# Strassen's products for three more projections, roots spread by TensorE, and S5 preparation in smaller steps

**Trace summary.** How to read it: one execution, slowest core, us unless ns; L and a number is a source line. 1 busy time by engine, 2 the same in 40 slices (tenths; PEclk the granted TensorE clock), 3 DMA queues, 4 the chain that set the end, 5 groups by cost and what they waited for, 6 DMA issues and landing times.

```text
span 1514.3 us, 23934 instructions
## 1 busy us (share of the span) xinstructions
PE 1483.1 (98%) x9302; PEld 1320.1 (87%) x9302; DVE 924.7 (61%) x2519; ACT 457.8 (30%) x1176; POOL 423.6 (28%) x456
## 2 busy tenths in 40 slices
PE   9999999999999999899999999999999999999997
PEld 7888888888778899799998888888887888999997
DVE  3968984595675246688536549618847742564434
ACT  2114444642343122210011352444524421222001
POOL 0002820021220026365420047000213200376642
PEclk9999999999999999899999999999999999999999
DMA  9533423496476459344464434234954844555541
GB/s 269 159 112 112 142 84 112 114 288 209 131 217 208 143 170 209 112 140 165 150 214 142 131 118 142 89 106 136 321 166 133 257 158 158 157 168 167 167 168 57
DMA packets 294453, 242.28 MB, mean 160 GB/s; under 512 B 31966, under 2 KB 292942, under 8 KB 293982
## 3 DMA queue, kind: packets, MB, share of 16 engines
q1 hardware_dynamic: 209392, 200.46, 42.0%
q10 hardware_dynamic: 84948, 40.29, 9.9%
HBM read 219.87 MB, written 21.12 MB: 159 GB/s over the span
## 4 chain that ended last, share of the span: by engine, by line
PE 80%; DVE 14%; ACT 2%; ACTq 1%; issue 1%; DMA 1%; POOL 0%; DVEq 0%
PE psum L629 46%; PE psum L957 24%; PE psum L653 2%; ACT arena L998 2%; PE psum L708 1%; PE psum L710 1%; DVE arena L1767 1%; PE psum L597 1%; PE psum L707 1%; DVE arena L1849 1%; PE psum L873 1%; DVE arena L1718 1%; DVE arena L1650 1%; DVE arena L1639 1%; PE psum L691 1%
## 5 line engine op out<-in xcount | busy, mean ns | idle before, releaser
L629 PE MATMUL psum<-arena 128*128 128x264 f32 x3840 | 872.9, 387 | 2.0 <-ACT arena L998 2.0
L629 PEld LDWEIGHTS psum<-arena 128*128 128x128 f32 x3840 | 725.9, 190 | 134.8 <-ACT arena L998 3.3
L957 PE MATMUL psum<-arena 128*128 128x132 f32 x3584 | 409.1, 276 | 0.2 <-ACT arena L998 0.2
L957 PEld LDWEIGHTS psum<-arena 128*128 128x128 f32 x3584 | 408.0, 190 | 0.5 <-issue 0.3
L998 ACT ACTIVATE arena<-psum 128x264 f32<-128x264 f32 (+13 forms) x532 | 202.2, 403 | 542.3 <-PE psum L629 260.6
L2279 POOL TENSOR_TENSOR arena<-arena 128x512 f32<-128x512 f32 x64 | 110.8, 1731 | 276.1 <-DVE arena L1665 276.1
L998 ACT ACTIVATE arena<-arena 128x128 f32<-128x128 f32 (+2 forms) x297 | 107.4, 436 | 112.1 <-DVE arena L2046 45.7
L2234 POOL PARTITION_BROADCAST arena<-arena x32 | 43.1, 1348 | 306.0 <-DMA arena<-sample_rows 204.5
L1849 DVE SCALAR_TENSOR_TENSOR arena<-arena 128x128 f32<-128x128 f32 x256 | 84.6, 402 | 21.5 <-ACT arena L998 19.7
L1665 DVE TENSOR_TENSOR arena<-arena 128x512 f32<-128x512 f32 x64 | 53.4, 835 | 51.8 <-PE psum L957 51.4
L2283 POOL TENSOR_TENSOR arena<-arena 128x512 f32<-128x512 f32 x64 | 83.6, 1306 | 0.0
(11 more groups left out here) (268 smaller groups left out, 1360.3 us busy)
## 6 DMA issues: line engine op xcount, KB each, us to landing
arena<-in_w_in SPq DMA_DIRECT2D x80, 1024.0 KB, 5.2
arena<-in_w_mlp_up SPq DMA_DIRECT2D x32, 1024.0 KB, 5.4
arena<-in_w_mlp_down SPq DMA_DIRECT2D x32, 1024.0 KB, 5.1
arena<-in_w_s_out SPq DMA_DIRECT2D x16, 1024.0 KB, 5.6
arena<-in_state_ret ACTq DMA_DIRECT2D x16, 512.0 KB, 7.3
out_new_ret_s<-arena ACTq DMA_DIRECT2D x16, 512.0 KB, 7.6
arena<-in_state_ssd ACTq DMA_DIRECT2D x16, 512.0 KB, 5.2
arena<-in_w_ret_out SPq DMA_DIRECT2D x8, 1024.0 KB, 5.2
```

What stands on the lines that cost most here:

```text
L629: mm = pe.matmul(banks[b % 4][:, 0:TOK], ring[:, c, k, (b % 2) * P:(b % 2) * P + P], rhs[:, k, :], start=(k == 0), stop=(k == 7))
L957: mm = pe.matmul(product(i), left[:, k, :], right[:, k, :], start=opens and k == 0 and (up or i in OPENS_BANK), stop=closes and k == 3 and ...
```

**Old kernel.**

| quantity | value |
|---|---|
| measured time, median of 3 | 1513.47 us (1512.6 to 1514.92) |
| profiled execution: its own time, its span | 1516.13 us, 1514.3 us |
| TensorE (PE) busy | 1483.1 us, 98% of the span |
| VectorE (DVE), ScalarE (ACT), GpSimd (POOL) busy | 924.7, 457.8, 423.6 us |
| 128x264 matmuls of the units (L629), records | 3840 |
| 128x132 matmuls of the MLP (L957), records | 3584 |
| granted TensorE clock at 620 to 630 us, 630 to 640 us | 0.59, 0.72 |
| records of TensorE in three stretches of 10 us from 610 to 640 us | 86, 22, 67 (91 in the full stretches behind) |

**Reference program.**

```python
xn = rmsnorm(h, p['norm1_w'])
proj = xn @ p['w_in']
u, z, xbc, dt, q, k, v, g, gates = jnp.split(proj, split_at, axis=-1)
...
y_b = gated_group_rmsnorm(y_ssd, z, p['ssd_norm_w']).astype(dt_) @ p['w_ssd_out']
# gated_group_rmsnorm: yf = y * silu(z); each of 4 groups: yf * rsqrt(mean(yf * yf) + EPS); then * w
...
merged = gate[:, :, 0] * y_a + gate[:, :, 1] * y_b + gate[:, :, 2] * y_c
h = h + (merged @ p['w_out']).astype(dt_)
hn = rmsnorm(h, p['norm2_w'])
h = h + (jnp.square(jax.nn.relu(hn @ p['w_mlp_up'])) @ p['w_mlp_down']).astype(dt_)
```

**Modification.** Units z, ssdo and wo are computed as the MLP's chunks are, in four chunks of seven products of 132 columns. Token sums for z are formed by GpSimd during x1, those for ssdo and wo by VectorE. The four root rows of SSD's norm are spread over the partitions by four TensorE matmuls (a row group each) before gate1's block 6, where GpSimd broadcast them before; the matmul of the group means moves from block 5 to block 4. ScalarE's square root stays before its drain of block 6. Tables for the keys and for the expansion of heads are dropped, and the S5 preparation of layer 1 is cut into more steps.

```diff
+FAST = [{"z", "ssdo", "wo"}, {"z", "ssdo", "wo"}]
+                def fast_chunk(key, rhs, ts, opens=True, closes=True, alone=True, before=None, order=IN_ORDER):
...
+                    for i in order:
+                        left, right = operands[i]
+                        if opens and (i in OPENS_BANK if order == IN_ORDER else i in (M1, M2, M3, M5)):
+                            use_ended(pe, BANK_BEFORE[key][PRODUCT_PLACE[i][0]])
+                        if i == M6:
+                            pe.wait_ge(s2_ready, n + 1)
...
+                        for k in range(4):
+                            if before:
+                                before(i, k)
+                            mm = pe.matmul(product(i), left[:, k, :], right[:, k, :],
...
-                    unit("gate1", xn, before=lambda b: group_means("sn") if b == 5 else None)
-                    unit("ssdo", xc[:, :, 0:TOK], ready="ssd_norm")
-                    unit("wo", m_, ready="merged")
+                    def root_rows():
+
+                        layer_wait(pe, lyr, "roots", 2)
+                        for hh in range(4):
+                            o = open_fill(f"sr{hh}")
+                            close_fill(pe.matmul(o[:, 0:TOK], ident[32 * hh:32 * hh + 32, 32 * hh:32 * hh + 1].to_broadcast([32, P]), roots[32 * hh:32 * hh + 32, :],
+                                                 start=True, stop=True, tile_position=(32 * hh, 0)), f"sr{hh}")
+
+                    def in_gate1(b):
+                        if b == 4:
+                            group_means("sn")
+                        elif b == 6:
+                            root_rows()
...
+                    def first_wo(i, k):
+                        if i in (M1, M2):
+                            layer_wait(pe, lyr, "merged", 2 * k + i + 1)
+                        elif i == M6 and k % 2 == 0:
+                            layer_wait(pe, lyr, "t_m_ready", k // 2 + 1)
...
-                            elif n in (13, 16, 19, 23):
-                                s5_input_matrices((13, 16, 19, 23).index(n))
+                            elif n in (14, 18, 22, 25):
+                                s5_input_matrices((14, 18, 22, 25).index(n))
...
                     for n in range(UP_CHUNKS):
-                        if n > 0:
+                        if n > 0 and n != 10:
                             squared_relu(n - 1)
                         at_chunk(n)
+                        if n == 10:
+                            squared_relu(n - 1)
...
+                    weight_sums((lyr, "ssdo", 0))
                     drained(dve, "sn")
                     V.reciprocal(roots, roots).then_inc(s["roots"], 1)
+                    weight_sums((lyr, "ssdo", 1))
...
+                    for c in range(RING):
+                        q, at = GROUP[lyr, "ssdo", c], O_U + PAIR * c
+                        combine(q, CHUNK[lyr, "ssdo", c], at)
+                        weight_sums((lyr, "ssdo", c + 2) if c < 2 else (lyr, "wo", c - 2))
+                        unit_drained(dve, lyr, "gate1", 2 * c + 2)
+                        dve.wait_ge(combined, 3 * q + 3)
+                        chain.link(V.scalar_tensor_tensor(pair_at(O_U, c), pair_at(O_QK, c), 1.0, pair_at(O_U, c), ALU.add, ALU.mult))
+                        for k in (2 * c, 2 * c + 1):
+                            V.tensor_tensor(m_[:, k, :], m_[:, k, :], u[:, k, :], ALU.add).then_inc(s["merged"], 1)
+                        if c % 2:
+                            layer_wait(dve, lyr, "merged", 2 * c + 2)
+                            token_sums(m_, t_m, c // 2, s["t_m_ready"])
...
-                        elif n == 8:
-                            powers()
-                        elif n == 9:
+                        elif 7 <= n < 11:
+                            powers(n - 7)
+                        elif n == 11:
                             input_factors()
```

More of the change, by code:

```diff
@@ L81, in constant_table @@
             t[:, C_WEND + tb * RET_H + h] = gamma ** (SEQ - 1 - tb * P - row)
[L82 to L85, removed]
+    t[:, C_CAUSAL:C_CAUSAL + P] = causal[:, :P]
     t[:, C_EPS] = EPS
@@ L136 @@
 M1, M2, M6, M5, M7, M4, M3 = range(7)
+IN_ORDER = (M1, M2, M6, M5, M7, M4, M3)
+TOKEN_SUMS_LAST = (M1, M2, M3, M6, M5, M7, M4)
 PRODUCT_PLACE = {M1: (0, 0), M2: (1, 0), M6: (1, HALF), M5: (2, 0), M7: (2, HALF), M4: (3, HALF), M3: (3, 0)}
 OPENS_BANK, CLOSES_BANK = (M1, M2, M5, M4), (M1, M6, M7, M3)
[L139 to L144, removed]
+O_SQB = O_TX
@@ L158 @@
 LOADS_PER_LAYER = len(UNITS) + MLP_CHUNKS // RING
 DVE_UNITS = ["u", "wo"]
[L160 to L169, removed]
+FAST = [{"z", "ssdo", "wo"}, {"z", "ssdo", "wo"}]
+SUMS_ON_DVE = {"z", "ssdo", "wo", "mlp"}
+NOT_DRAINED = {"ssdo"}
+RAW, CHUNK, GROUP, DRAINED, BANK_BEFORE, SLOT_BEFORE, CHUNKS_IN_ORDER = {}, {}, {}, {}, {}, {}, []
@@ new lines, in count_uses, with new_chunk, banks_of_group @@
+def count_uses():
+    raw, drains = 0, {"act_drained": 0, "dve_drained": 0}
+    banks, slots, groups = [("x_drained", b + 5) for b in range(4)], [None] * RING, 0
+    def new_chunk(key):
+        CHUNK[key] = len(CHUNKS_IN_ORDER)
+        CHUNKS_IN_ORDER.append(key)
+        slots[key[2] % RING] = ("chunk_done", len(CHUNKS_IN_ORDER))
+    def banks_of_group(g):
+        return [("m1_kept", g + 1)] + [("combined", 3 * g + i) for i in (1, 2, 3)]
+    for lyr in range(DEPTH):
+        for name in UNITS:
+            eng = "dve_drained" if name in DVE_UNITS else "act_drained"
+            for c in range(RING):
+                SLOT_BEFORE[lyr, name, c] = slots[c]
+                if name in FAST[lyr]:
+                    new_chunk((lyr, name, c))
+                    GROUP[lyr, name, c], BANK_BEFORE[lyr, name, c] = groups, banks
+                    banks, groups = banks_of_group(groups), groups + 1
+                    if name not in NOT_DRAINED:
+                        drains[eng] += 1
+                        DRAINED[lyr, name, 2 * c] = DRAINED[lyr, name, 2 * c + 1] = (eng, drains[eng])
+                    continue
+                for b in (2 * c, 2 * c + 1):
+                    raw, drains[eng] = raw + 1, drains[eng] + 1
+                    RAW[lyr, name, b], DRAINED[lyr, name, b], BANK_BEFORE[lyr, name, b] = raw, (eng, drains[eng]), banks[b % 4]
+                    banks = [DRAINED[lyr, name, b] if i == b % 4 else x for i, x in enumerate(banks)]
+                slots[c] = ("proj_filled", raw)
+        for n in range(MLP_CHUNKS):
+            key = (lyr, "mlp", n)
+            SLOT_BEFORE[key] = slots[n % RING]
+            new_chunk(key)
+            GROUP[key] = groups
+            if n < UP_CHUNKS or n % RING == 0:
+                BANK_BEFORE[key] = banks
+            if n < UP_CHUNKS or n % RING == RING - 1:
+                banks, groups = banks_of_group(groups), groups + 1
+    return groups
@@ L172, in mixer_fills @@
+GROUPS = count_uses()
 def mixer_fills(lyr):
@@ L186, in mixer_fills @@
                                          + ([f"sa{m + 1}"] if m < 7 else []))] + ["sy7"]
-        + ["sn"]
+        + ["sn"] + [f"sr{i}" for i in range(4)]
         + ["sst0", "sst1", "n2"]
@@ L544, in prep, with tokens @@
+                def tokens(t):
+                    return [t[:, i, :, :] for i in range(4)]
                 def prep(lyr):
@@ L748, in s5_states_and_steps, with in_z, before @@
                         sample_rows()
[L750 to L755, removed]
+                    def in_z(c):
+                        def before(i, k):
+                            if k > 0:
+                                return
+                            if c == 0 and i == M6:
+                                layer_wait(pe, lyr, "t_xn_ready", 1)
+                            elif c == 0 and i == M5:
+                                s5_toeplitz(1)
+                            elif c == 2 and i == M5:
+                                s5_outputs(1)
+                        return before
+                    for c in range(RING):
+                        fast_chunk((lyr, "z", c), xn, tokens(t_x), before=in_z(c))
                     s5_states_and_steps()
@@ L891, in mixer, with first_ssdo @@
                     unit("gate2", xn)
-                    unit("gate1", xn, before=lambda b: group_means("sn") if b == 5 else None)
-                    unit("ssdo", xc[:, :, 0:TOK], ready="ssd_norm")
-                    unit("wo", m_, ready="merged")
+                    def root_rows():
[9 more added lines that the diff above has]
+                            root_rows()
+                    unit("gate1", xn, before=in_gate1)
+                    def first_ssdo(i, k):
+                        if i == M1:
+                            drained(pe, f"sr{k}")
+                        elif i == M6 and k % 2 == 0:
+                            layer_wait(pe, lyr, "t_xc_ready", k // 2 + 1)
+                    for c in range(RING):
```

(100 more changed lines are left out.)

418 lines of the change are left out of this document (190 added, 228 removed).

**Effect.** Change in run time: +2.9%.

The changed kernel takes 1556.03 us (1555.92 to 1562.45), the kernel before 1513.47 us: slower by 42.6 us, ratio 1.0294 with a 95% interval of 1.0252 to 1.0335. The profiled execution after has a span of 1554.0 us, 39.7 us longer than before. TensorE's busy time fell from 1483.1 to 1476.8 us, its share of the span from 98% to 95%.

The account below looks back on a forecast made before the run. TensorE, busy in 98% of the span, was taken to bound the kernel. Strassen units -19 us, preparation -11 and new waits, small matmuls and lower clock +24 sum to -6: 1507 us, range 1495 to 1518.

Parts of the forecast that it names:

- the preparation in smaller steps should end the wait of 7.1 us: First MLP: finer S5 preparation steps end TensorE's 7.1 us wait and the low clock behind it, giving back 11 us.
- The Strassen units: Units z, SSD out, last projection: each falls from 28.6 to 25.5 us on TensorE; two layers give back 19 us.
- The wait for the roots: Before gate1's block 6: TensorE waits for square root and reciprocal, about 4.4 us after block 5; two layers pay 9 us.
- The wait at the last projection: Last projection waits for SSD's last fold, two weight sums, gate and merge: about 4 us, 8 in two layers.
- Behind z and at the first MLP chunk: The first MLP chunk and the stretch behind z may add 4 us; the price behind z was called least sure.
- The prediction's own slower outcome, 1518 us: VectorE late at z and every boundary, TensorE's clock falling after each gap: some 10 us more; slower given 0.18.
- The lower clock: TensorE running at a lower clock after the new gaps: 1.5 us added.

**Why the prediction was wrong.**

The prediction named 1507 us; the change measured 1556.03. The main cause is the S5 preparation in the first MLP, a term that the prediction had with the wrong sign: a gain of 11 us was forecast, and that MLP grew from 227.0 to 254.2 us. With the preparation of before put back, the changed kernel took 1532.4 us; with nothing but TensorE's transposes of the S5 slices one chunk later, 1531.5 us. So of the 49 us between forecast and measurement some 35 are the preparation's (11 us of gain forecast, 23.6 us of loss measured). The other 14 are the rest's: without the preparation the prediction's terms come to 5 us of loss, and the run with the old preparation measured 19.3.

**The step that failed: "the preparation in smaller steps should end the wait of 7.1 us", and give back 11 us.** The change did end that wait. But the prediction put new waits in the first MLP at nothing: it read only how long the steps are, not where their end stands against their use. Before, a slice's last part is made in the step behind chunk 11, 14, 17 or 21, and TensorE transposes it ahead of chunk 13, 16, 19 or 23: a whole chunk, 6.4 us, lies between. In the change the last parts stand behind chunks 13, 17, 21 and 24, and the transposes ahead of 14, 18, 22 and 25, the very next ones. A step begins when its chunk has been folded, so TensorE has nothing left to run and waits for the whole step. TensorE is the engine that bounds the kernel, so each such wait goes into the time. The timeline of the changed kernel, 643 to 668 us, shows the first of the four:

```profile
650.55 1.02 DVE L1732 TENSOR_TENSOR arena<-arena 128x128 f32<-128x128 f32 x1
...
651.38 1.37 POOL L2471 TENSOR_TENSOR arena<-arena 128x528 f32<-128x528 f32 x1
651.50 1.40 DVE L1733 TENSOR_TENSOR arena<-arena 128x128 f32<-128x128 f32 x1
...
661.41 0.43 DVE L1803 TENSOR_TENSOR arena<-arena,psum 128x264 f32<-128x264 f32 x1
...
665.35 0.42 DVE L1740 TENSOR_TENSOR arena<-arena 128x256 f32<-128x256 f32 x1
...
665.83 2.39 PE L654 MATMUL psum<-arena 128*128 128x128 f32 x10 [9.88 <-DVE arena L1740]
```

Line 1803 ends a fold, lines 1732 to 1740 make one part of a slice, and line 654 is the transposes. VectorE closes its fold at 661.84 us, then makes the last two parts, and TensorE starts 0.06 us after them. Some of the 9.88 us is VectorE's lateness: the two parts of the step before ran from 650.55 to 658.9 us, held up beside GpSimd's sums. In all, TensorE waits 30.2 us for slice parts. That lost slack is the cause, and not VectorE's load from the Strassen units, is shown by two runs: the kernel before with its transposes one chunk earlier took 1542.9 us, 30.0 us more, and the kernel before with the change's preparation alone took 1533.1 us, with 30.6 us of the same waits. The gain of 11 us that the prediction expected exists: with the parts spread further and a chunk of slack kept, the kernel before takes 1504.5 us, 10.8 us less than without.

The smaller steps did not end the wait of 7.1 us by themselves, as far as the rows show. TensorE waited there for ScalarE to drain S5 transposes, and ScalarE had its squared ReLU ahead of these drains, which waits for a fold on VectorE. The change also turns this order on ScalarE round at chunk 10. Squared ReLU and drains in the kernel before, 600 to 640 us:

```profile
624.58 0.65 ACT L1442 ACTIVATE arena<-arena 128x528 f32<-128x528 f32 x1 [10.99 <-DVE arena L2074]
...
625.80 4.34 ACT L998 ACTIVATE arena<-psum 64x256 f32<-64x256 f32 x10
```

Drains and the end of that fold in the changed kernel, 612 to 636 us:

```profile
627.60 4.16 ACT L1072 ACTIVATE arena<-psum 64x256 f32<-64x256 f32 x10 [4.73 <-PE psum L633]
...
629.78 0.43 DVE L1803 TENSOR_TENSOR arena<-arena,psum 128x264 f32<-128x264 f32 x1
```

The drains now begin 2.6 us before the fold ends (630.21 us), released by TensorE's transposes and not by VectorE. In the old order they would stand behind it; an estimate from these rows, with the kernel before's 1.3 us from fold to drain and 0.9 us from drain to TensorE, is a wait of some 3.5 us. No run has the smaller steps without the new order, so the two are not parted by measurement.

**The Strassen units: the saving on TensorE was right.** The prediction took 3.1 us off each unit, by the prices of two matmul shapes. The prices held (0.449 us for 264 columns and 0.228 us for 132), and the part of the span that holds the two z units, without gate2 to MLP, shrank by 7.5 us, where z alone was to give 6.2. For SSD out and the last projection the saving follows from the prices; their stretches grew all the same, by the waits told below.

**The wait for the roots: right in size, the slower matmuls behind it missed.** TensorE was forecast to wait about 4.4 us a layer for the square root and reciprocal; it waited 4.12 us a layer, 8.2 in all. With ScalarE's square root earlier the kernel took 1544.9 us, 11.1 us less, so some 3 us lay behind the two waits: gate1's last two blocks took 9.04 us behind the wait in layer 0 and 7.42 us without it.

**The wait at the last projection: too small.** For VectorE's fold, weight sums, gate and merge about 4 us a layer was forecast and 5.77 measured; the gate and the two merging sums took 1.78 and 1.75 us beside GpSimd's sums. The matmuls behind the wait ran 27.89 us for 218 records in layer 0 and 26.47 us in layer 1, against 24.89 us in the kernel with the weight sums moved behind the merge. That kernel took 1541.1 us, 14.9 us less; its gate and merging sums took 0.71 and 0.78 us and its wait 1.20 us.

**Behind z and at the first MLP chunk: near the forecast.** 4 us was forecast. The wait behind z grew from 0.18 to 1.06 us a layer. The stretch from the MLP's first matmul to the norm's matmul ahead of the fourth chunk grew from 19.3 to 22.4 us in layer 0 and from 19.0 to 20.2 us in layer 1. That is some 6 us. The prediction's own slower outcome, 1518 us, had VectorE late at z and at every boundary; VectorE was late at the last projection, but behind z TensorE waits for ScalarE's queue.

**The lower clock: far too small.** 1.5 us was forecast for the whole, and in the changed kernel each wait of 3 to 10 us brought about 1.5 to 3 us of slower matmuls. An estimate from the rows behind them, against the same matmuls in kernels without the wait, is 2.4, 2.0, 2.8 and 2.2 us for the four transposes, 1.6 and 1.7 us behind the roots, 3.0 and 1.6 us at the last projections: some 17 us. Stretches of the changed kernel (us, length, busy us and counts of TensorE, its weight loads, VectorE, ScalarE, GpSimd, then TensorE's granted clock, DMA share and GB/s):

```profile
486.00:488.00 2.00, 2.00 (x12) 1.33 (x7) 1.97 (x5) 0.00 (x0) 1.73 (x1) 0.57 0.00 0
...
528.00:532.00 4.00, 4.00 (x18) 4.00 (x19) 1.82 (x5) 0.28 (x1) 0.00 (x0) 0.50 0.00 0
...
536.00:540.00 4.00, 4.00 (x38) 4.00 (x37) 3.79 (x6) 0.28 (x1) 1.98 (x2) 1.00 0.44 131
```

Behind the wait for the roots the granted clock is 0.57. Right behind the wait at the last projection TensorE runs at 0.50 of its clock, the lower of its two levels (1.2 GHz), and leaves 18 records in 4 us where it later leaves 38.

**The sum.** The changed kernel's two stretches from gate2 to the MLP grew by 10.0 and 8.5 us where Strassen's products alone would have taken 6.2 off each; the first MLP grew by 27.2 us; the end of the kernel grew by 1.5 us and all the rest shrank by 7.5 us. With the transposes later, the square root earlier and the weight sums behind the merge, all three, the kernel took 1497.7 us, and with the slice parts spread as well 1490.9 us, 0.985 of the time before.

**What to carry to other kernels.**

When a producer's steps are moved among a consumer's, write down for each product after which chunk it is finished and ahead of which it is used; finer steps brought no gain here where the last one ended at its use, and one chunk between them was worth 25 to 30 us. Behind the boundary of two dependent products, what the next operand needs goes first on the engine that makes it, and sums for later chunks go behind it. Price a wait of TensorE at its length and the slower matmuls after it.

**What the runs showed of the hardware.**

TensorE's clock was low behind waits much shorter than the 7.1 us in the kernel before: the 16 records of the S5 transposes took 3.67 us behind a wait of 3.36 us (granted clock 0.66 at 730 to 740 us, around them), and 1.91 us without one. It is not the same each time: behind a wait of 3.33 us the same transposes took 1.97 us in the kernel before with the new preparation alone. Behind a wait of 1.98 us at the second MLP chunk, 112 records took 12.88 us in the changed kernel and 14.55 us in the kernel with the transposes one chunk later. Behind 1.20 us no loss is seen: 218 records in 24.89 us, 0.114 us each.

VectorE's operations with both inputs in SBUF were held up by a GpSimd sum that had begun before them. The gate of SSD out began 0.56 us behind the start of a GpSimd sum of 1.77 us, ended 0.57 us behind its end and so took 1.78 us; without a GpSimd sum beside it the gate took 0.71 us. A weight sum that began 0.05 us before that GpSimd sum kept its 0.69 us, and a fold operation with one input in PSUM kept its 0.42 us in the middle of another. The Trainium skill, "SBUF — State Buffer", section "SBUF: two separate sides", says that the two engines share a pair of ports, that whichever operation starts first holds it for its whole length, and that VectorE needs it, against a GpSimd operation that reads SBUF, when two inputs lie in SBUF. The rows of this case agree.
